# Rotary embedding in a hybrid decoder: the pair swap moved from a VectorE shuffle to a TensorE matmul

### What is the reference?

```python
def rope(x, pos):
    half = ROT_DIM // 2                       # 8
    inv = ROPE_THETA ** (-jnp.arange(half, dtype=jnp.float32) / half)
    ang = pos.astype(jnp.float32)[:, None] * inv[None, :]
    cos = jnp.cos(ang)[:, None, :]
    sin = jnp.sin(ang)[:, None, :]
    xr = x[..., :ROT_DIM].astype(jnp.float32)
    x1, x2 = xr[..., :half], xr[..., half:]
    rot = jnp.concatenate([x1 * cos - x2 * sin, x2 * cos + x1 * sin], axis=-1)
    return jnp.concatenate([rot.astype(x.dtype), x[..., ROT_DIM:]], axis=-1)

p = jnp.einsum('btd,dn->btn', h, w_in)
...
q_a = rope(pq.reshape(B, T, NSA_HEADS, HEAD_DIM), pos)
...
kv_cmp, kv_sel, kv_win = kv_rot(pcmp), kv_rot(psel), kv_rot(pwin)
```

### What was edited?

A constant matrix `rot` (128x128, entries 1 and -1, the sign included) is added to the constants. For each rotary tile TensorE multiplies the copied tile by `rot` into banks 4 and 5, in a new function `post`, called one tile behind the projection. VectorE no longer shuffles: it multiplies the product in PSUM by `sin`, the tile by `cos` in place, and adds. For the window key tile the new matmuls wait until VectorE has copied the gates out of banks 4 and 5. The sine table loses its sign, and the buffer `ropec` is gone.

```diff
@@ build / tensor / project
+                def post(i):
+                    pe.wait_ge(sems["proj_ev"], at(pe, "proj_ev", l, i + 1))
+                    if i in ROPE:
+                        r = ROPE.index(i)
+                        if r >= 1:
+                            pe.wait_ge(sems["rope_done"], at(pe, "rope_done", l, r))
+                        if i == WINK:
+                            pe.wait_ge(sems["gate_ev"], at(pe, "gate_ev", l, 1))
+                        mm(ps[:, 4, 0:H2], rot, PT[:, i, 0:H2], start=True, stop=True)
+                        mm(ps[:, 5, 0:H2], rot, PT[:, i, H2:T], start=True, stop=True).then_inc(sems["rot_ps"], 1)
+
...
+                    if i >= 1:
+                        post(i - 1)
                     if i >= 2:
                         nat(i - 2)
-                pe.wait_ge(sems["proj_ev"], at(pe, "proj_ev", l, NT))
+                post(NT - 1)
                 cumulate(l)
@@ build / vector / project
-                    if r:
-                        dve.wait_ge(sems["rope_done"], at(dve, "rope_done", l, r))
-                    v.tensor_tensor(ropec, PT[:, i, :], C("cos"), ALU.mult)
-                    link(v.stream_shuffle(ropet, PT[:, i, :], PARTNER))
-                    link(v.tensor_tensor(ropet, ropet, C("sin"), ALU.mult))
-                    v.tensor_tensor(PT[:, i, :], ropec, ropet, ALU.add).then_inc(sems["rope_done"], 1)
+                    dve.wait_ge(sems["rot_ps"], at(dve, "rot_ps", l, r + 1))
+                    v.tensor_tensor(half(ropet), pair(4), half(C("sin")), ALU.mult)
+                    link(v.tensor_tensor(PT[:, i, :], PT[:, i, :], C("cos"), ALU.mult))
+                    v.tensor_tensor(PT[:, i, :], PT[:, i, :], ropet, ALU.add).then_inc(sems["rope_done"], 1)
@@ constants
+    rot = np.zeros((P, P))
+    for h in range(P // DH):
+        for d in range(8):
+            rot[h * DH + d + 8, h * DH + d] = -1.0
+            rot[h * DH + d, h * DH + d + 8] = 1.0
+    put("rot", rot)
```

More of the change, by code:

```diff
@@ L49 @@
 CONST, _c = {}, 0
-for _n, _w in (("ident", P), ("upper", P), ("ones", 7 * P), ("later", P), ("nupper", P),
+for _n, _w in (("ident", P), ("rot", P), ("upper", P), ("ones", 7 * P), ("later", P), ("nupper", P),
                ("nones", P), ("cos", T), ("sin", T), ("group", 64), ("row8", 8), ("row4", 8), ("mine", 8),
@@ L77 @@
 NG = 2 * (NMG + NOUT) + NF
-ACT_CHAIN, DVE_CHAIN = 12, 94
+ACT_CHAIN, DVE_CHAIN = 12, 87
 PAIRS = [("nsa", t) for t in range(4)] + [("fox", 0), ("fox", 1)]
@@ L210, in u_dmas @@
     return {"cmp": 4, "selk": 8, "selv": 8, "wink": 1, "winv": 1}.get(u[0], 4)
-PARTNER = [c + 8 if c < 8 else c - 8 if c < 16 else c for c in range(32)]
 def layer_counts():
@@ L220, in layer_counts @@
     c = dict(sq_ready=32, sq_used=24, sum_ps=4, rs_ready=4, rinv_ok=4, x_11=4, h_ready=4 * KD, x_upd=2 * KD,
-             proj_ps=NT, proj_ev=NT, rope_done=len(ROPE), nat_ps=len(NAT), nat_ev=len(NAT),
+             proj_ps=NT, proj_ev=NT, rot_ps=len(ROPE), rope_done=len(ROPE), nat_ps=len(NAT), nat_ev=len(NAT),
              new_ps=1, new_ev=1, gate_ps=1, gate_ev=1, gate_sig=1, lf_abs=1, lf_ln=1, lf_done=1, cum_ps=1, cum_ev=1, cum_parts=1,
@@ L308, in build @@
         sq, rs, sqsum = ar(0, 4, H2), ar(2 * T, 2, H2), ar(3 * T, 2, H2)
-        ropet, ropec, knat = ar(0, T), ar(5140, T), ar(T, len(NATV) + 2, TT * P)
+        ropet, knat = ar(0, T), ar(T, len(NATV) + 2, TT * P)
         natS = ring[:, 0, 2048:2048 + len(NAT) * P].rearrange("p (a b) -> p a b", b=P)
@@ L378, in build @@
         identb, mcausal, mstrict, mcmpb = (maskb[:, i * P:(i + 1) * P] for i in range(4))
-        ident = C("ident")
+        ident, rot = C("ident"), C("rot")
         o0 = CONST["upper"][0]
@@ L2225, in constants @@
         for o in (0, 8):
-            cos[h * DH + o:h * DH + o + 8], sin[h * DH + o:h * DH + o + 8] = np.cos(ang), np.sin(ang) if o else -np.sin(ang)
+            cos[h * DH + o:h * DH + o + 8], sin[h * DH + o:h * DH + o + 8] = np.cos(ang), np.sin(ang)
     put("cos", cos)
```

### What did one profiled run look like?

How to read it: one execution, slowest core, us unless ns; L and a number is a source line. 1 busy time by engine, 2 the same in 40 slices (tenths; PEclk the granted TensorE clock), 3 DMA queues, 4 the chain that set the end, 5 groups by cost and what they waited for, 6 DMA issues and landing times.

```text
span 2675.8 us, 43318 instructions
## 1 busy us (share of the span) xinstructions
PE 2461.9 (92%) x13339; PEld 1919.3 (72%) x13339; DVE 953.7 (36%) x1949; ACT 527.2 (20%) x1336; POOL 653.3 (24%) x588
## 2 busy tenths in 40 slices
PE   7998788878999999999999988887799999999997
PEld 6887444445888788888888764444468888888886
DVE  5105565321232532323240255553122244223423
ACT  1013222224122111110001232222232221111100
POOL 0000122121133334433300002212113233344331
PEclk9999799798999999999999989998899999999999
DMA  4434344072212212212334343433622212222220
GB/s 167 172 94 119 102 126 134 28 225 95 95 65 94 95 64 95 90 49 87 107 115 148 98 108 115 128 107 102 180 71 95 95 64 95 64 94 85 66 87 32
DMA packets 268763, 270.85 MB, mean 101 GB/s; under 512 B 29130, under 2 KB 228034, under 8 KB 268274
## 3 DMA queue, kind: packets, MB, share of 16 engines
q1 hardware_dynamic: 235186, 243.18, 29.1%
q10 hardware_dynamic: 33344, 24.79, 3.1%
HBM read 258.30 MB, written 17.97 MB: 103 GB/s over the span
## 4 chain that ended last, share of the span: by engine, by line
PE 82%; DVE 7%; issue 4%; SPq 2%; ACT 2%; DMA 2%; ACTq 1%; POOL 0%; DVEq 0%; POOLq 0%
PE ps L1099 34%; PE ps L1225 9%; PE ps L637 6%; PE ps L702 5%; PE ps L703 5%; PE ps L994 3%; PE ps L810 2%; PE ps L858 2%; PE ps L919 2%; PE ps L671 1%; PE ps L672 1%; PE ps L766 1%; PE ps L709 1%; DVE arena L1928 1%; PE ps L879 1%
## 5 line engine op out<-in xcount | busy, mean ns | idle before, releaser
L1099 PE MATMUL ps<-hT,ring 128*128 128x260 f32 x1344 | 306.5, 385 | 5.6 <-DVE hT L1718 5.6
L1099 PEld LDWEIGHTS ps<-hT,ring 128*128 128x128 f32 x1344 | 257.3, 192 | 46.4 <-DVE hT L1718 6.5
L1608 POOL TENSOR_SCALAR ring<-ring,rr,gnat 128x31 f32<-128x31 f32 (+2 forms) x192 | 100.7, 534 | 525.1 <-DVE rr L1848 273.4
L1099 PE MATMUL ps<-hT,units 128*128 128x260 f32 x928 | 213.2, 382 | 0.0
L1099 PEld LDWEIGHTS ps<-hT,units 128*128 128x128 f32 x928 | 176.3, 190 | 27.1
L702 PE MATMUL ps<-hT,ring 128*128 128x260 f32 x640 | 194.8, 386 | 0.0
L703 PE MATMUL ps<-hT,ring 128*128 128x260 f32 x640 | 194.1, 385 | 0.0
L637 PE MATMUL ps<-cst,ring 128*128 128x128 f32 (+1 forms) x704 | 128.9, 294 | 55.8 <-POOL ring L1608 20.1
L637 PEld LDWEIGHTS ps<-cst,ring 128*128 128x128 f32 (+1 forms) x704 | 78.7, 143 | 114.0 <-issue 56.9
L1099 PE MATMUL ps<-arena,units 128*128 128x260 f32 x704 | 158.1, 383 | 0.4 <-DVE arena L2092 0.4
L1099 PEld LDWEIGHTS ps<-arena,units 128*128 128x128 f32 x704 | 133.6, 190 | 21.6 <-issue 1.2
(11 more groups left out here) (332 smaller groups left out, 4299.4 us busy)
## 6 DMA issues: line engine op xcount, KB each, us to landing
ring<-in_w_in SPq DMA_DIRECT2D x22, 2048.0 KB, 7.8
units<-in_cache_fox_kv SPq DMA_DIRECT2D x192, 128.0 KB, 2.2
ring<-in_w_ffn_gate SPq DMA_DIRECT2D x22, 1024.0 KB, 5.2
ring<-in_w_ffn_up SPq DMA_DIRECT2D x22, 1024.0 KB, 7.7
ring<-in_w_ffn_down SPq DMA_DIRECT2D x16, 1408.0 KB, 6.5
units<-in_cache_sb_kv SPq DMA_DIRECT2D x112, 128.0 KB, 2.2
units<-in_cache_nsa_cmp_kv SPq DMA_DIRECT2D x96, 128.0 KB, 2.7
units<-in_cache_nsa_sel_kv SPq DMA_DIRECT2D x192, 64.0 KB, 2.0
```

What stands on the lines that cost most here:

```text
L1099: last = mm(ps[:, bank, 0:H2], w[:, k, :], a[:, k, :], start=first and k == 0, stop=True, skip_group_check=True)
L1608: last = nc.gpsimd.tensor_scalar(p, p, one, gnat[:, i, c:c + 1], ALU.mult, ALU.mult)
```

### What were the times without the change?

| what | value |
|---|---|
| median of 3 runs | 2679.36 us (2677.62 to 2693.33) |
| the profiled execution's own time | 2677.62 us |
| its span | 2675.8 us |
| TensorE (PE) busy, share of span | 2461.9 us, 92% |
| VectorE (DVE) busy | 953.7 us, 36% |
| ScalarE (ACT) busy | 527.2 us, 20% |
| PE share of the chain that ended last | 82% |
| mean granted TensorE clock | 0.961 of full speed |

### Faster or slower?

Change in run time: +0.65%.

The changed kernel took 2700.53 us (median of 9 runs, 2688.45 to 2714.46); the kernel before took 2681.19 us in the runs beside it (median of 9, 2676.04 to 2693.33). The ratio is 1.0065, with a 95% interval of 1.0044 to 1.0087, so by the ratio the change costs about 17.4 us (12 to 23 us); the two medians differ by 19.3 us. The profiled execution of the changed kernel took 2690.18 us and has a span of 2688.2 us, 12.4 us above the span before.

A forecast was written before the change was run, and what follows sets the result against it. The prediction took TensorE to set the time where the change acts: 12.3 us of matmuls plus 1.6 us of stalls made 13.9 us, less perhaps 1 us, giving 2692 us, 0.5% above before, range 2682 to 2702 us.

The forecast's parts named there:

- TensorE bounds the stage and VectorE has slack: At the first projection, TensorE sets the time; VectorE idles 4.19 us before a rotary tile, so removing its shuffle gives about nothing.
- A matmul pair costs 0.88 us, fourteen cost 12.3 us: On TensorE's projection chain, each rotary tile needs two matmuls of 0.44 us; 14 tiles need 12.3 us.
- Operands are ready except at the gates, where TensorE stalls for 0.8 us a layer: The window key tile's matmuls wait for VectorE to copy the gates from banks 4 and 5: 1.6 us in all.
- The sum of 13.9 us, less perhaps 1 us that later waits take up: Whole kernel: 12.3 us of matmuls plus 1.6 us of stalls, less perhaps 1 us; predicted 2692 us.
- Later waits take up 1 us: Later waits in the kernel were to take up perhaps 1 us of the 13.9 us sum.
- The halved clock for longer as the way to a loss of over 1%: TensorE's break at the gates doubles some 15 us of matmuls a layer, ending near 2708 us; chance of such loss 0.05.

### Why the kernel became slower, and what the prediction missed

The measured loss is 17.4 us (interval 12 to 23 us). Its main cause is shown: 28 float32 matmuls of 260 columns, 0.44 us each and 12.3 us together, stand in TensorE's stream in a stage that TensorE bounds. The changed kernel without these matmuls, all its waits kept, took 2688.73 us against 2700.53 us, 11.8 us less. With the matmuls and TensorE's new waits added to the kernel before, and VectorE left as it was, the time was 2702.98 us against 2680.02 us: the whole loss. With each matmul done twice the changed kernel took 2710.69 us. Over the traces without these matmuls, with one set and with two sets of them, the projection stage of the two layers grew by 24.4 us, 15.3 us for the first set and 9.1 us for the second; without the time of the gate matmuls, which ran at different clocks in these executions, it was 11.8 us for each. The rest of the loss, some 5 us, goes with TensorE's stalls at the gates (1.4 us in the trace) and with a lower granted clock, and what lowers that clock stays open.

The forecast was 2692 us, 13 us above before, in a range of 2682 to 2702 us; the measured 2700.53 us lies near its upper end. Its steps:

- **TensorE bounds the stage and VectorE has slack.** Right. The kernel before without the shuffle was no faster, ratio 1.0004 (0.9981 to 1.0026), though VectorE's busy time fell from 953.7 to 942.8 us. In the changed kernel VectorE sits idle 5.85 us instead of 4.19 us before a rotary tile.
- **A matmul pair costs 0.88 us, fourteen cost 12.3 us.** Right: the stage grew by 12.2 us a set on average, and the kernel without them took 11.8 us less. The one pair behind the stall is the exception, with 2.11 us at the halved clock.
- **Operands are ready except at the gates, where TensorE stalls for 0.8 us a layer.** Right in place and nearly in size: 0.70 us in each layer. With four transposes moved ahead of the window key tile's rotation the stall vanished from the trace, though the time did not fall measurably (2703.08 us).
- **The sum of 13.9 us, less perhaps 1 us that later waits take up.** This is the step that was mis-sized: the sum forecast about 13 us and the loss is 17.4 us, though 13 us is inside its interval. It priced the matmuls and the stall and put the granted clock at nothing. In the projection stage of the two profiled executions, 17.6 us are 12.3 us of matmuls, 1.4 us of stalls and 3.9 us of TensorE running slower. Of the 3.9, about 1.1 us is at the kernel's start, where the first 16 matmul records took 6.42 us against 5.30. The kernel before without its shuffle also took 6.57 us there, so it is variation and not the change:

```profile
30.07 5.30 PE ps L709 x16
```

```profile
29.98 6.42 PE ps L717 x16
```

The other 2.8 us (an estimate from the rows) are at the gates of both layers. About 2.1 us are in the gate matmuls, which ran at a granted clock of 0.64 and 0.62 where before they had 0.70 and 0.75. About 0.7 us is behind them. The window key tile's pair took 2.11 us there instead of 0.88, but the kernel before lost nearly as much at the halved clock behind its gates, on other work. That the change caused these 2.8 us is not shown: each comes from one execution, and in layer 0 the 64 gate matmuls took 9.64 us in the kernel before and 8.46 us in the kernel before without its shuffle, with the same work on TensorE.

- **Later waits take up 1 us.** Not shown. The profiled execution after is only 12.4 us above the one before, but what it won back goes with the clock outside the stage. It was 9.3 us behind at the end of layer 0's projection stage (218.6 against 209.3 us), 5.3 us at one group of matmuls (486.0 against 480.7), 0.7 us at another (532.4 against 531.7), 5.1 us at a third (697.1 against 692.0), and 13.5 us behind at the end of layer 1's projection stage (1536.4 against 1522.9). In the stretch from 480 or 486 to 532 us the granted clock was 0.70 before and 0.87 after. Before:

```profile
480.00:532.00 52.00, 40.68 (x205) 23.38 (x208) 17.14 (x41) 15.31 (x41) 8.72 (x14) 0.70 0.04 12
```

and after:

```profile
486.00:532.00 46.00, 33.78 (x199) 19.14 (x200) 16.70 (x37) 14.87 (x40) 8.78 (x14) 0.87 0.04 13
```

So the changed kernel won and lost some 4 us at a time in stretches that nothing in the change touches. A reader who compared only the two spans would have found the prediction nearly exact, for a reason that is chance.

- **The halved clock for longer as the way to a loss of over 1%.** The prediction gave a loss of that size a chance of 0.05. At most the 2.8 us at the gates came. Its price was also worked out wrongly: doubling 15 us of matmuls in each of two layers adds 30 us, and on top of the forecast 2692 us that is near 2722 us, not 2708.

What the clock adds over a whole run can be estimated. Among executions of one and the same kernel, each 0.001 of mean granted clock goes with about 1.7 us (the kernel before: 2667.79 us at 0.966, 2692.64 us at 0.953, about 1.9 us). Put to the same clock as the kernel before with that slope (an estimate), the changed kernel lies 15.7 us above it over 26 executions, the kernel before with the added matmuls and waits on TensorE 14.4 us, every rotation twice 27.3 us, the changed kernel with the transposes moved ahead 16.4 us, the change without matmuls 3.2 us, and the kernel before without its shuffle 0.2 us below. That is the order of the theory, 12 us a set and 3 us for the order and the waits; it shows no gain from covering the stall. The rest of the measured differences is a lower mean clock: 0.957 over the 26 executions of the changed kernel against 0.959 over 27 of the kernel before, and 0.957 for the change without matmuls (10 executions). Every rotation twice had 0.959 in 4 executions, so more matmuls do not lower it by themselves. Whether some other part of the change does, or the few executions mislead, stays open.

### What carries over to other kernels?

Before moving work from a slack engine to the matmul engine, price it at the stream's rate: here 0.44 us for each float32 matmul of 260 columns, straight onto the end time, against a 0.73 us shuffle whose removal was worth nothing. Where the new work shares PSUM banks with something another engine must first copy out, independent matmuls or transposes between the two take the stall out of the trace; here, at 0.70 us in each of two layers, it was too small for a gain in time to be seen. And when an effect is under 1%, cut the touched stage out of the traces and compare it there as well, because a stretch that the change did not touch moved here by 4.6 us between two executions. Even then one execution of each kernel leaves some 2 us open.

### What did the runs show of the hardware that was not expected?

TensorE's granted clock fell to the halved level (1.2 of 2.4 GHz) while TensorE was busy 10.8 of 10.8 us with 28-column matmuls, and it stayed there for some 2 to 7 us of transposes and 260-column matmuls behind them. How high the granted clock was over the 10.8 us at the gates differed between kernels that run the same gate matmuls there: 0.60 to 0.82. It was 0.60 to 0.68 in the three kernels with one set of added matmuls, whose gate matmuls begin 80.3 to 80.9 us after the first projection matmul in layer 0; 0.70 to 0.82 in the three without, where they begin after 74.1 to 75.4 us; and 0.79 and 0.73 with two sets, where they begin after 85.9 us. That it depends on when they begin would fit these rows, but was only argued. The Trainium skill, "TensorE: Matmul & The Clock Gate", section "What's actually happening", says that how many matmuls run at the low clock at a kernel's start is "run-variable". The first 16 matmul records of the projection agree in that they took 5.30 to 6.83 us in seven kernels that do nearly the same work up to there. The profile's granted clock over them reads 0.50 in the execution with 6.83 us and 1.00 in the other six, so there the records' durations, and not the clock row, show how slowly TensorE ran.
